# Order of the suffix-sum products in the stick-breaking attention of a two-block forward pass

## The diff under test

`suffix_sums` now runs over the parts first and over the units inside: the high parts of units 0, 1 and 2, then the low parts of units 0, 1 and 2. `sb_rev` is still counted once for each unit, at its low product, in the order 0, 1, 2. In groups 1 and 2 the dense panel `out_part(..., g - 1, 1)` was issued in two halves with unit 0's suffix products between them; now it is one call ahead of all suffix products. Group 3 keeps its half panel on either side of the suffix sums and the values, and group 0 its order around them. The number of products is the same, and the streams of ACT, DVE, POOL and SP are the same but for line numbers (lines behind the change are 4 lower).

```diff
                 def suffix_sums(g, units=(0, 1, 2)):
                     slot = 3 * g % 6
-                    for i in units:
-                        parts = ((sb_hi, sb_his), (sb_lo, sb_los))
-                        for soft, stored in parts:
+                    for soft, stored in ((sb_hi, sb_his), (sb_lo, sb_los)):
+                        for i in units:
                             pe.wait_ge(stored, 3 * g + i + 1)
                             if i == 2:
                                 pe.matmul(ps[:, 6, :], sb_ones[:, :], soft[:, slot:slot + 2, 0:256], start=False,
                                           stop=True, skip_group_check=True)
                             done = pe.matmul(ps[:, 4 + i, :], sb_suffix[:, :], soft[:, slot + i, :], start=False, stop=True,
                                              skip_group_check=True)
-                        done.then_inc(sb_rev, 1)
+                            if soft is sb_lo:
+                                done.then_inc(sb_rev, 1)
...
                 out_part("sb", out, 0, 0)
-                out_part("sb", out, 0, 1, (0,))
-                suffix_sums(1, (0,))
-                out_part("sb", out, 0, 1, (1,))
-                suffix_sums(1, (1, 2))
+                out_part("sb", out, 0, 1)
+                suffix_sums(1)
                 values(1)
                 scores(2)
                 out_part("sb", out, 1, 0)
-                out_part("sb", out, 1, 1, (0,))
-                suffix_sums(2, (0,))
-                out_part("sb", out, 1, 1, (1,))
-                suffix_sums(2, (1, 2))
+                out_part("sb", out, 1, 1)
+                suffix_sums(2)
                 values(2)
```

## The program it belongs to

```
z = einsum('bqkgd,bskd->bkgqs', qb, kf)               # 16 heads, 4 key/value heads, 256 x 256, strictly causal
log_1m_beta = where(mask, log_sigmoid(-z), 0.0)       # = -softplus(z)
rev  = cumsum(log_1m_beta, reverse=True)              # suffix sums over the keys
excl = rev shifted by one key
a = where(mask, exp(log_sigmoid(z) + excl), 0.0)
o = einsum('bkgqs,bskd->bqkgd', a, vf)
x = x + o @ b_w_o
```

## Where the time went without the edit

| | |
|---|---|
| median of 3 runs | 1680.0 us (1679.63 to 1680.35) |
| the profiled execution's own time | 1681.82 us |
| its span in the trace | 1680.0 us |
| PE busy | 1639.7 us, 98% of the span |
| PE weight loads busy | 1378.1 us |
| DVE busy | 1085.0 us |
| ACT busy | 931.6 us |
| POOL busy | 87.9 us |
| mean DMA | 174 GB/s |

### One profiled run, no edit

How to read it: one execution, slowest core, us unless ns; L and a number is a source line. 1 busy time by engine, 2 the same in 40 slices (tenths; PEclk the granted TensorE clock), 3 DMA queues, 4 the chain that set the end, 5 groups by cost and what they waited for, 6 DMA issues and landing times.

```text
span 1680.0 us, 25862 instructions
## 1 busy us (share of the span) xinstructions
PE 1639.7 (98%) x9646; PEld 1378.1 (82%) x9646; DVE 1085.0 (65%) x1551; ACT 931.6 (55%) x1424; POOL 87.9 (5%) x123
## 2 busy tenths in 40 slices
PE   7999999999999999999999999999999999999997
PEld 5788888887668888888888888888888888678886
DVE  4866776446767764577644666775577754777754
ACT  5743665454866654565545636654475645865643
POOL 1422000001000000200001000000010000000000
PEclk9999999999999999999999999999999999999999
DMA  7421455563214554555557444555545555235552
GB/s 269 151 102 56 173 197 185 193 265 146 101 51 151 177 198 175 213 175 178 198 201 263 175 154 172 200 184 203 208 170 186 192 209 182 94 127 198 191 203 81
DMA packets 41202, 291.77 MB, mean 174 GB/s; under 512 B 4864, under 2 KB 5024, under 8 KB 6560
## 3 DMA queue, kind: packets, MB, share of 16 engines
q1 hardware_dynamic: 40000, 282.75, 46.9%
q0 software_dynamic: 1120, 7.88, 1.4%
HBM read 289.57 MB, written 1.05 MB: 173 GB/s over the span
## 4 chain that ended last, share of the span: by engine, by line
PE 89%; DVE 4%; ACT 3%; issue 2%; POOL 1%; DMA 0%; SPq 0%; ACTq 0%; POOLq 0%; DVEq 0%
PE ps L671 26%; PE ps L676 13%; PE ps L640 13%; PE ps L648 13%; PE ps L641 13%; PE ps L1050 2%; PE ps L687 1%; DVE w_lo L2176 1%; PE ps L849 1%; PE ps L850 1%; PE ps L858 1%; PE ps L1342 1%; ACT w_hi L1522 0%; PE ps L1356 0%; PE ps L1268 0%
## 5 line engine op out<-in xcount | busy, mean ns | idle before, releaser
L2176 DVE TENSOR_TENSOR w_lo<-raw,w_hi 128x1024 fp32r<-128x1024 f32 x516 | 612.9, 1216 | 271.0 <-ACT w_hi L1522 270.8
L1522 ACT ACTIVATE w_hi<-raw 128x1024 fp32r<-128x1024 f32 x516 | 518.3, 1039 | 301.6 <-PE ps L648 289.3
L671 PE MATMUL ps<-h_both,w_hi 128*128 128x512 f32 x1920 | 483.3, 393 | 3.3 <-DVE h_both L2189 2.5
L671 PEld LDWEIGHTS ps<-h_both,w_hi 128*128 128x128 f32 x1920 | 345.7, 189 | 67.4 <-DVE h_both L2189 3.9
L676 PEld LDWEIGHTS ps<-h_both,w_lo 128*128 128x128 f32 x1920 | 261.9, 190 | 18.8
L676 PE MATMUL ps<-h_both,w_lo 128*128 128x256 f32 x1920 | 267.6, 282 | 0.0
L640 PE MATMUL ps<-w_hi,hid_hi 128*128 128x512 f32 x672 | 262.4, 391 | 0.2 <-ACT w_hi L1522 0.2
L641 PE MATMUL ps<-w_hi,hid_lo 128*128 128x512 f32 x672 | 261.6, 389 | 0.0
L2256 DVE TENSOR_TENSOR tm<-ps,tm 128x512 f32<-128x512 f32 x120 | 82.9, 691 | 156.4 <-ACT tm L1617 155.9
L648 PE MATMUL ps<-w_lo,hid_hi 128*128 128x512 f32 x672 | 180.9, 389 | 0.0
L1617 ACT ACTIVATE tm<-ps 128x512 f32<-128x512 f32 x120 | 71.7, 598 | 180.9 <-PE ps L676 180.9
(11 more groups left out here) (343 smaller groups left out, 1387.7 us busy)
## 6 DMA issues: line engine op xcount, KB each, us to landing
raw<-in_stream SPq DMA_DIRECT2D x266, 1024.0 KB, 4.8
ns_w<-in_ns_w POOLq DMA_DIRECT2D x1, 4096.0 KB, 15.7
ln_rows<-in_ln_rows POOLq DMA_DIRECT2D x2, 1024.0 KB, 9.5
const<-in_const SPq DMA_DIRECT2D x1, 1044.0 KB, 15.4
x_sb<-in_x SPq DMA_DIRECT2D x2, 512.0 KB, 6.0
out<-x_row SPq DMA_DIRECT2D x4, 256.0 KB, 3.0
row<-in_fin_rows SPq DMA_DIRECT2D x1, 512.0 KB, 19.2
row<-in_fin_rows POOLq DMA_DIRECT2D x1, 512.0 KB, 3.8
```

Source lines behind the costliest of these rows:

```text
L671: pe.matmul(bank[c], w_hi[:, slot, cols], h_both[:, :, k, :], start=(k == 0), stop=False)
L1522: act.activation(w_hi[:, static % 2, part], raw[:, static % RING, part], ACT.Copy).then_inc(hi_ready, 1)
L2176: dve.tensor_tensor(w_lo[:, static % 2, part], raw[:, static % RING, part], w_hi[:, static % 2, part].bitcast(F32), ALU.subtract).then_inc ...
```

## Measured

About level: a run takes 0.3% more time than it did.

The changed kernel takes 1685.13 us (median of 9 runs, 1683.40 to 1691.73) against 1680.35 us before (9 runs on the same chip, 1679.63 to 1685.48). The ratio is 1.003 with a 95% interval of 1.0018 to 1.0043: slower by 0.3%. The profiled execution took 1685.35 us, its span is 1683.5.

What follows compares the result with a forecast made beforehand. PE bounds the kernel (busy 98% of the span), with ACT's sequence setting group ends in this stage. Group shifts of 1.13 + 1.08 + 1.12 + 1.12 = 4.45 us on 1680.0 gave 1684.5 us, range for all cases 1682.5 to 1686.0.

Steps and rivals of the forecast that it cites:

- The step that carried it: Group 0, suffix products: unit 0's low product starts at 1435.81 instead of 1434.69, behind unit 2's high part; scores 1.13 us later.
- The sum: Stick-breaking stage, groups 0 to 3: shifts of 1.13, 1.08, 1.12 and 1.12 us add to 4.45 us.
- The lags: PE and ACT in the stage: product to weights 0.43, unit 1's weights 1.45, values' load 0.63, next scores 1.44 us.
- The panel ahead: Groups 1 and 2: covers waits of 0.58 and 0.22 us, gains nothing; without the new wait at most 0.80 us each.
- Behind the stage: From 1476 us on PE sets the pace to the end, so the 4.45 us shift is not absorbed.
- The signs: Changed profile: ACT idle about 1.1 us per group, `sb_w` wait over a microsecond, span 4 to 5 us longer, clock 1.00.
- the clock paragraph: Values of every group: PE stands about 1.1 us, granted clock stays 1.00; a slow stretch would cost 1.5 us each.
- Rival 2: Values in the stage paced by the last low product, not the first: not slower, 1679.6 us; chance 0.05.
- Rival 3: Shift of one or two groups regained where PE waits for something it doesn't set: 1682.2 us; chance 0.07.
- rival 4: Clock falls behind the new stalls in the four groups: 6.1 us more, 1690.6 us; chance 0.03.

## Review

### Why the prediction was right

**The step that carried it.** Unit 0's low product moves from the second place to the fifth, behind the wait for unit 2's high part. Forecast for group 0: low product 1.24 us after the start of that high part, scores 5.19 us after it. Measured: 1434.72 - 1433.45 = 1.27 and 1438.67 - 1433.45 = 5.22. Moving this one product back gave back everything.

**The sum.** 1.13 + 1.08 + 1.12 + 1.12 = 4.45 us forecast, 1.16 + 1.12 + 1.16 + 1.15 = 4.59 measured. The 0.03 to 0.04 us a group that was missing is the lag from an operand's end to the product that waited for it: 1433.45 + 0.63 = 1434.08 to 1434.14 is 0.06 and not 0.04, and the next-but-one product came 0.24 and not 0.23 later. The lags read from rows of the kernel before held to hundredths: 0.43 from product to weights, 1.44 for weights and split, 0.64 and 1.44 to the scores. The forecast median was 1684.5, the measured one 1685.13. The kernel before had 1680.35 beside it and not the 1680.0 of the forecast, and 1680.35 + 4.60 = 1684.95. That the median comes within 0.2 us of this is luck: nine runs of the changed kernel spread over 8 us. The length of the stage is what bears out the sum.

**The profiled execution** was forecast at 1686.3 and took 1685.35: the stage grew as worked out, and its start was 1.12 us earlier, which no step of mine concerned.

**A reading that was too wide.** The prediction takes from the page that what only moves work on ACT or DVE costs nothing. In this stage it doesn't hold: moving ACT's split alone took 3.7 us off the changed kernel, and moving it alone in the version with the panel ahead took off 1.6 (55.11 to 53.48). The prediction's own sum rests on ACT's order in this stage, so the forecast did not suffer by it.

**Who paced groups 1 and 2.** The prediction says that ACT's sequence set the end of group 1 as it did in group 0. In the trace of the kernel before, the values of groups 1 and 2 don't wait for ACT:

```profile
1451.71 1.06 PEld L934 LDWEIGHTS ps<-sb_w,kv_tm 128*64 128x64 f32 x12 [0.35 <-issue]
```

They start 0.32 us behind the last low product. ACT's path comes to the same place: its weights of unit 1 end at 1451.04 + 0.59 = 1451.63, and with the lags of the prediction the scores would follow at 1453.11, 0.05 us ahead of the measured 1453.16. The two paths were a near tie, so a late ACT cost nearly its whole delay there too, and the sum holds. The run with the panel alone shows the tie: the last product comes 0.55 us earlier, the values then wait for ACT, and the group gains 0.03.

**The panel ahead** was priced at nothing because the wait for unit 2's high part would take the place of the waits removed. That is what the rows of group 1 show, and the run with the panel alone shows nothing gained also where that wait is not in front of unit 0's low product, because ACT's sequence is the longer one there. The prediction's bound for what the panel could gain, 0.80 us in each of groups 1 and 2, was read from group 1 alone; in group 2 PE waited 0.23 us before.

**Behind the stage** nothing was absorbed: the difference of 3.48 us between the two traces is the same at the next layer's first transposes and at its sums.

**The signs.** ACT's pause of 1.05 to 1.07 us came as told. The wait for `sb_w` inside the values is above a microsecond on the weight load (1.24 us in group 0, 1.18 in group 1) but 0.79 and 0.72 us on PE's matmuls, where the clock paragraph had put 1.1. The span is 3.5 us longer and not 4 to 5, by the earlier start of the stage in that execution.

**Rival 2**, the values paced by the last low product, fell: in the changed kernel's group 1 PE stands 0.72 us inside the values for unit 1's weights, long after the last low product. With the panel ahead alone it is early too, and nothing is gained. **Rival 3** fell with the table above, **rival 4** with the granted clock: 1.00 over the whole stage, where PE has pauses of 0.8 us or so in the values and 6.2 us without work in all. The Trainium skill weighed in the prediction ("TensorE: Matmul & The Clock Gate", "HAM oscillation — how this bites in real kernels") tells of a kernel whose waits are longer than the bursts of matmuls between them. The pauses here are shorter than the work between them, and in this stage the trace shows no loss of clock; it doesn't test the section's case.

### What to carry to other kernels

When two engines hand work back and forth in strict order, look at which product releases the other engine first, and at what that engine has queued behind its wait. Grouping work by kind puts the first release behind the last input; here that cost a full microsecond a group, though PE had the same products and waited no longer in front of them. And work that needs nothing belongs ahead of a wait and not behind it: the same split cost 0.93 us a group behind the pause and nothing inside it.

### What the runs showed of the hardware

The spread of the runs of one kernel, 1678 to 1687 us for the kernel before, is far larger than that of the stage, which repeats to a few hundredths wherever its order is unchanged (groups 0, 2 and 3 take 11.54 to 11.57 us in every trace that has their order and the split as before). It goes with TensorE's mean granted clock: executions of the kernel before with a mean of 0.991 to 0.994 took 1683.2 to 1687.4 us, those with 0.996 to 0.999 1678.0 to 1682.3. In the stage the clock is 1.00 in every trace here, also where the mean of the execution is 0.991 or 0.992 (the split last in all groups, the panel alone). The places where it falls lie ahead of the stage: around 150 us, behind many small products in a row (737 in 25 us), and around 450 us. The profiled execution of the kernel before, three stretches:

```profile
125.00:150.00 25.00, 22.96 (x737) 22.00 (x731) 12.18 (x19) 8.97 (x13) 6.85 (x7) 1.00 0.02 4
150.00:175.00 25.00, 23.27 (x170) 18.85 (x169) 20.38 (x26) 6.36 (x8) 6.65 (x6) 1.00 0.45 163
440.00:460.00 20.00, 17.09 (x109) 11.77 (x107) 16.69 (x77) 16.94 (x49) 0.00 (x0) 0.87 0.23 88
```

The run with the panel ahead alone, same stretches, same code there:

```profile
125.00:150.00 25.00, 23.89 (x720) 23.46 (x717) 12.45 (x19) 8.80 (x12) 6.35 (x7) 0.89 0.02 4
150.00:175.00 25.00, 25.00 (x160) 21.19 (x157) 19.00 (x24) 6.37 (x8) 6.65 (x6) 0.77 0.36 127
440.00:460.00 20.00, 17.05 (x113) 12.13 (x113) 17.42 (x65) 16.04 (x47) 0.00 (x0) 0.96 0.32 107
```

A mean of 0.77 lies between the two levels of 2.4 and 1.2 GHz: it comes out if the lower one held for nearly half of that stretch. This run came to the transposes at 175.95 us of the kernel before 2.84 us late. Between 362 and 509 us it won 1.1 of them back, in the stretch where the kernel before had the lower clock of the two; the changed kernel, with 0.93 from 440 to 460, won the same 1.1, and that is the head start it had at the stage. This was read and not tested by a run of its own, and it is not all: the profiled execution of the run with the order in groups 0 and 3 alone, at 1.00 in both early stretches, came to the same transposes 1.26 us early (174.69). So a difference of a microsecond or two between single executions says nothing of a change late in this kernel; the length of the stage does.
